# A hybrid attention layer on eight cores: column sums by an addition and four matmuls, the norm weight on VectorE, another order of loads, splits and half jobs

## The chip, the cores and the metric

The kernel runs on the 8 cores of one Trainium2 chip. No core waits for another; each reads the whole input and writes its own 256 rows of the output. The metric is device time in microseconds (us) of the slowest core.

## The reference, cut to what matters

One layer over a sequence of 2048 frames of width 1024 in float32:

```python
h = rms_norm(x, g_pre)
z = h @ w_in + b_in                       # q, k, v, gates, forget logits, merge gates
ya = swa_sink_attention(qa, ka, va) * silu(ga)      # 8 heads, 2 kv heads, window of 2 chunks
yb = forgetting_attention(qf, kf, vf, log_f) * silu(gf)   # 8 heads, causal, full length
merged = sigmoid(ma) * (ya @ w_br_a) + sigmoid(mb) * (yb @ w_br_b)
return x + rms_norm(merged @ w_out, g_post)
```

with `rms_norm(x, g) = x * rsqrt(mean(x*x) + 1e-6) * g`.

## The kernel before, in words

Each core owns two blocks of 128 frames (OWN = 256 rows, tiles 0 and 1; tile 2 is a halo) and computes keys and values of all 16 blocks by itself. Every matmul of the projections is done in float16 with a high and a low part of both operands, three products (high x high, high x low, low x high), so one "job" of a projection is 8 k-tiles x 3 = 24 matmuls. A weight panel is "split": ScalarE (ACT, or GpSimd for `pool_hi` panels) writes the high part (L1061, L918), VectorE the low part (`low_part`, L1240), for the `k` panels and `("v", 2)` GpSimd (L928, L930).

`Schedule` (L154 to L391) writes one list of steps by hand; each engine walks the same list and does its share, so an engine's order is the list's order and an instruction that waits holds up all behind it on that engine. Semaphores join the engines. The parts are:

1. **Start.** Tiles 0 and 1 of x (transposed, feature on partitions) need the RMS norm at once. ACT squares each half of a tile (L1030), VectorE reduces the squares over the k-tiles (L1248), TensorE sums over partitions with a matrix of ones in float32 (L1472), ACT takes the root (L1040), VectorE the reciprocal (L1253) and multiplies (L1276), ACT and VectorE make the high and low parts h_own (L1067, L1296). GpSimd has multiplied x by the norm weight meanwhile (L867, L875). The small constants `data` come glued to the first tile (`x_first`) and are copied out by GpSimd (L870). The first projections run pass by pass as operands arrive (`high_parts`, `low_rows`, `low_weights`, L1533).
2. **Projections of all blocks** in chunks of up to 4 tiles (L1516 values, L1523 keys and the core's own q). Later tiles get their row sums from a second, untransposed copy of x (`x_rows`, squared by ACT at L1035); the inverse norms go on a diagonal (L1265) and through TensorE (L1482), then VectorE multiplies (L1289). `between` spreads these stages over the jobs.
3. **The local branch's keys and values** (`ka`, three `va` jobs, L1520), each `va` evacuated by VectorE, ACT and VectorE in turn, and the first gates.
4. **Attention** of 8 heads, in the hand-written ORDER of L142: scores (L1598), bias and maximum (L1359), exp (L1108), transposes (L1646), high and low part of the probabilities (L1124, L1395), values (L1623), with gate and merge-gate jobs (L1523) as filler. Their panels use a ring of `RING = 3` places in SBUF; a split waits until the job that last read its place is done.
5. **The end.** Branch jobs `br` d = 0 to 7 (L1496, 24 matmuls) give the merged rows (VectorE L1225, L1230, ACT L1095, VectorE L1232), the output matmuls `out` k = 0 to 7 (L1661, 12 each) follow two jobs behind; then squares (L1143), mean, root, scaling (L1438) and residual (L1444), and four stores (L847).

All loads are issued from SP's queue, in the list's order, some behind a wait: weight panels into `WST = 3` stages (L771), w_out panels into `WST_OUT = 4` (L778), x (L755), rows (L761).

## Time and profile before

| | |
|---|---|
| median of 3 runs | 392.81 us (392.80 to 394.83) |
| the profiled execution, its own time | 395.53 us |
| its span on the slowest core (core 3) | 393.8 us; other cores 390.0 to 392.6 |
| TensorE matmul busy | 367.6 us, 93% of the span |
| VectorE / ScalarE / GpSimd busy | 260.2 / 210.7 / 88.5 us |
| moved by DMA | 59.99 MB |

A row of the timeline or of a group gives start, duration, engine, line, operation, output<-input, form and count; in brackets the idle time before it and what ended it. A row of the windows gives, for one stretch, busy time and instruction count of each engine, the granted TensorE clock (1.00 is 2.4 GHz, 0.50 is 1.2 GHz), the DMA share and GB/s. TensorE's float32 matmuls are recorded twice each.

### The profile page before, as it was taken

To read this page: it belongs to the slowest core of one execution; us is meant where nothing else is said; L and a number is where in the kernel's file an instruction comes from. 1 tells how busy PE (TensorE), PEld (TensorE's weight loads), DVE (VectorE), ACT (ScalarE), POOL (GpSimd) and SP (SyncE) were. 2 spreads that over 40 slices of the span, in tenths; PEclk is the share of its full clock that TensorE was granted. 3 is DMA by queue.
4 is the path that set the end of the run, shared out by engine and by line. 5 is a ranking of instruction groups with operands and counts; after the bars stand their busy time and mean duration, and the time that the engine had idled before them with its cause. 6 is when DMAs were issued, how large, how long until landed. Compare 5 with 4: busy or idle time off the path is not lost.

```text
span 393.8 us, 8162 instructions; the slowest of 8 cores (390.0 to 393.8 us)
## 1 busy us (share of the span) xinstructions
PE 367.6 (93%) x3101; PEld 284.3 (72%) x3101; DVE 260.2 (66%) x658; ACT 210.7 (54%) x447; POOL 88.5 (22%) x101
## 2 busy tenths in 40 slices
PE   1599799999999999999999899999999999899994
PEld 1478588556886468874588778888898888786651
DVE  2866866338463635453327477998899898677775
ACT  3575662725553453523335365676687668374623
POOL 3388300400431130402020014412222212100000
PEclk9999899999999999999999999999999999999998
DMA  7998976251246131110130545876755538857002
GB/s 178 309 331 270 251 252 218 55 213 55 105 163 226 43 109 54 55 55 0 37 45 13 151 123 209 240 205 192 215 153 176 178 92 263 277 188 284 7 0 107
DMA packets 18063, 59.99 MB, mean 152 GB/s; under 512 B 1994, under 2 KB 3434, under 8 KB 18026
## 3 DMA queue, kind: packets, MB, share of 16 engines
q1 hardware_dynamic: 18026, 59.48, 48.2%
q8 instruction: 25, 0.41, 0.5%
q14 instruction: 12, 0.10, 0.1%
HBM read 58.19 MB, written 1.28 MB: 151 GB/s over the span
## 4 chain that ended last, share of the span: by engine, by line
PE 70%; DMA 10%; DVE 9%; ACT 5%; issue 3%; SPq 2%; POOL 1%; DVEq 0%
PE bank L1523 33%; PE bank L1516 19%; DMA w_stage<-w_p 8%; PE bank L1496 5%; PE bank L1661 4%; PE bank L1598 3%; PE bank L1646 3%; DMA x_stage<-x_tiles 3%; DVE w_ring L1240 2%; DVE scores_odd L1359 1%; DVE probs_t L1395 1%; PE bank L1623 1%; ACT w_ring L1061 1%; PE bank L1482 1%; PE bank L1625 1%
## 5 line engine op out<-in xcount | busy, mean ns | idle before, releaser
L1523 PE MATMUL bank<-h_own,w_ring 128*128 128x256 f16 (+1 forms) x792 | 93.0, 274 | 1.6 <-issue 1.6
L1523 PEld LDWEIGHTS bank<-h_own,w_ring 128*128 128x128 f16 x792 | 76.3, 98 | 12.5 <-issue 1.7
L1516 PE MATMUL bank<-wv,h_chunks 128*128 128x260 f16 x672 | 78.3, 277 | 0.2 <-DVE h_chunks L1303 0.2
L1516 PEld LDWEIGHTS bank<-wv,h_chunks 128*128 128x128 f16 x672 | 66.4, 99 | 11.0 <-issue 0.4
L1523 PE MATMUL bank<-h_chunks,wk 128*128 128x512 f16 (+1 forms) x384 | 74.1, 352 | 0.0
L1523 PEld LDWEIGHTS bank<-h_chunks,wk 128*128 128x128 f16 x384 | 37.5, 98 | 33.9
L1240 DVE SCALAR_TENSOR_TENSOR w_ring<-w_stage,w_ring 128x1024 f16<-128x1024 f32 x42 | 51.7, 1231 | 7.4 <-ACT w_ring L1061 6.1
L1182 DVE SCALAR_TENSOR_TENSOR keys<-bank,bias,keys 64x512 f16<-64x512 f32 (+1 forms) x40 | 25.7, 643 | 45.4 <-ACT keys L988 44.9
L988 ACT ACTIVATE keys<-bank,bias 64x512 f16<-64x512 f32 (+1 forms) x40 | 23.8, 596 | 46.2 <-PE bank L1523 45.9
L918 POOL TENSOR_SCALAR w_ring<-w_stage 128x1024 f16<-128x1024 f32 x19 | 20.8, 1095 | 87.3 <-PE bank L1523 82.5
L1124 ACT ACTIVATE probs_t<-bank 128x512 f16<-128x512 f32 x40 | 23.6, 589 | 24.9 <-PE bank L1646 24.9
L981 ACT ACTIVATE values<-bank 128x256 f16<-128x256 f32 x32 | 12.2, 381 | 31.8 <-PE bank L1516 31.6
L1395 DVE SCALAR_TENSOR_TENSOR probs_t<-bank,probs_t 128x512 f16<-128x512 f32 x40 | 26.9, 683 | 2.9 <-ACT probs_t L1124 2.9
L897 POOL TENSOR_TENSOR h_chunks<-x_stage,h_chunks 128x2048 f16<-128x2048 f32 x5 | 20.4, 4073 | 34.1 <-ACT h_chunks L1081 34.1
L1289 DVE SCALAR_TENSOR_TENSOR x_stage<-x_stage,data,bank 128x256 f32<-128x256 f32 (+1 forms) x64 | 24.7, 457 | 0.1
L1061 ACT ACTIVATE w_ring<-w_stage 128x1024 f16<-128x1024 f32 x23 | 24.2, 1053 | 0.7 <-DMA w_stage<-w_p 0.4
L1170 DVE SCALAR_TENSOR_TENSOR forget_z<-bank,data 128x4 f32<-128x4 f32 x32 | 5.2, 163 | 29.0 <-ACT values L981 28.7
L1496 PE MATMUL bank<-y_t,w_ring 128*128 128x256 f16 x192 | 21.9, 273 | 0.6 <-DVE y_t L1427 0.6
L1598 PE MATMUL bank<-keys,q 128*128 128x128 f16 (+3 forms) x112 | 21.6, 296 | 0.4 <-DVE peak L1359 0.3
L906 POOL COPY q<-q 64x256 f16<-64x256 f16 x16 | 6.3, 395 | 68.5 <-ACT q L995 41.8
L1661 PE MATMUL bank<-w_out,merged 128*128 128x512 f16 x96 | 21.7, 379 | 0.0
L1496 PEld LDWEIGHTS bank<-y_t,w_ring 128*128 128x128 f16 x192 | 18.7, 98 | 4.1 <-ACT merge_gates L1017 0.8
(174 smaller groups left out, 558.9 us busy)
## 6 DMA issues: line engine op xcount, KB each, us to landing
w_stage<-w_p SPq DMA_DIRECT2D x44, 512.0 KB, 4.7
x_stage<-x_tiles SPq DMA_DIRECT2D x16, 512.0 KB, 6.0
c_row<-forget_c SPq DMA_DIRECT2D x8, 576.0 KB, 4.5
x_rows_early<-x_natural SPq DMA_DIRECT2D x8, 512.0 KB, 7.0
w_out_stage<-w_p SPq DMA_DIRECT2D x8, 512.0 KB, 5.9
x_rows<-x_natural SPq DMA_DIRECT2D x7, 512.0 KB, 8.0
c_row<-forget_c SPq DMA_DIRECT2D x8, 448.0 KB, 4.5
w_stage_early<-w_v SPq DMA_DIRECT2D x2, 520.0 KB, 9.0
```

Of the source, the lines that this page charges most:

```text
L988: ins = act.activation(k_st[rows, 2 * i + odd, cols], src[rows, 0:cols.stop - cols.start], ACT.Identity, bias=bias(b32, "kf", i, rows))
L1061: act.activation(w_parts(panel)[0], w_in_stage(panel), ACT.Copy, scale=SC_W).then_inc(w_hi, 1)
L1124: act.activation(pt[:, v % RING, 0, 0:n], tp[t % 2][:, 0:n], ACT.Copy, scale=SC_P).then_inc(pt_hi, 1)
L1182: ins = dve.scalar_tensor_tensor(out=k_st[other, 2 * i + odd, cols], in0=src[rows, 0:cols.stop - cols.start], scalar=bias(b32, "kf", i, ro ...
L1240: dve.scalar_tensor_tensor(out=w_parts(panel)[1], in0=w_in_stage(panel), scalar=SC_W, in1=w_parts(panel)[0], op0=ALU.mult, op1=ALU.subtrac ...
L1289: dve.scalar_tensor_tensor(out=x_k, in0=x_k, scalar=data[:, D_G + k:D_G + k + 1], in1=inverse, op0=ALU.mult, op1=ALU.mult).then_inc(normed ...
L1395: dve.scalar_tensor_tensor(out=pt[:, v % RING, 1, 0:n], in0=tp[t % 2][:, 0:n], scalar=SC_P, in1=pt[:, v % RING, 0, 0:n], op0=ALU.mult, op1 ...
L1496: ins = pe.matmul(dst[:, br * OWN:(br + 1) * OWN], w[a][:, br * PAIRS + k, :], y_t[:, b, br, k, :], start=i == 0, stop=i == len(todo) - 1)
L1516: ins = pe.matmul(dst[:, 0:2 * VP], h_of(c, a)[:, k, t * P:(t + 1) * P], wv16[:, b, k, 2 * g * VP:2 * (g + 1) * VP], **flags)
L1523: ins = pe.matmul(dst[:, 0:n_cols], w[a][:, k, :], h_of(c, b)[:, k, 0:n_cols], **flags)
L1598: ins = pe.matmul(to, q16[:, 1, part, h, cols], k_st[:, h, s0 * P:(s0 + b - a) * P], start=part == 0, stop=part == 1 and not mask)
L1661: ins = pe.matmul(out_bank[t][half][:, :], m16[:, a, k, t * P:(t + 1) * P], w_out16[:, k, b, half * D // 2:(half + 1) * D // 2], start=k = ...
```

## The change

What it does, part by part:

- **Column sums**: VectorE adds the two quarters of each half (one addition 128x256) in place of the reduction, and TensorE sums with four matmuls in place of two.
- **Norm weight** of tiles 0 and 1: by VectorE, two multiplications 128x512 for each tile, in place of GpSimd; `data` is a load of its own (256 columns) behind the two halves of the tile.
- **Order at the start**: panel 0's split behind the root, `norm` and `hilo` ahead of the low part of panel 0, panel 1's high part on GpSimd; the first jobs in smaller passes (one panel, 130 columns, at a time).
- **Queue**: x of piece 2 and panels 6 and 7 are issued ahead of the list, x of piece 3 behind the rows of `("sq", 2, 1)`; w_out panels 0 and 1 at the last bias, 2 and 3 at the splits of w_out 0 and 1, `x_own` and `g_post` at that of w_out 2.
- **Splits**: the one behind `ka` moves ahead of it, one moves from before the first scores to behind `("bias", 0, 1)`, one in chunk 1 by a job; a fourth place for panels is used once the rows of x are squared.
- **Halves**: three jobs near the end of attention are begun early: the last two merge-gate jobs with 12 of 24 matmuls, the first branch job with 18 of 24 (its two branches interleaved).
- **Tail**: for the second tile of rows both last k's of one half, then of the other; VectorE's instructions in another order.

```diff
-FIRST_JOBS = [("v", 0, 0), ("v", 1, 0), ("v", 0, 1), ("v", 1, 1)] + [("k", 0, j) for j in range(4)]
+PASSES = {("v", 0, 0): [(0, 0, 0), (0, 0, 1), (1, 0, None), (0, 1, 0), (0, 1, 1)],
+          ("v", 1, 0): [(0, 0, None), (0, 1, None), (1, 0, None)],
...
         add(("columns", 0))
-        split(("v", 0))
         job(("ss", 0))
         add(("root", 0))
+        split(("v", 0))
+        add(("norm", 0))
+        add(("hilo", 0))
+        add(("lo", ("v", 0)))
         split(("v", 1))
-        add(("norm", 0))
-        add(("lo", ("v", 0)))
-        add(("hilo", 0))
-        add(("high", ("v", 0, 0)))
-        add(("low_h", ("v", 0, 0)))
+        for _ in range(3):
+            add(("pass", ("v", 0, 0)))
...
-                if c == 1 and i in (0, 4):
+                if c == 1 and i in (1, 4):
                     split_ahead()
...
         add(("band",))
-        own_jobs(2 + FILL_FIRST)
+        split_ahead()
+        own_jobs(2 + FILL_FIRST, split_later=1)
...
-                        for j in {"YT": last[1:2], "y": last[2:3]}.get(kind, []):
+                            add(("job", last[1]))
                             self.jobs.append(todo.pop(0))
-                            add(("job", j))
+                            add(("first", last[2]))
+                        elif kind == "y":
+                            self.jobs.append(todo.pop(0))
+                            add(("job", last[2]))
+                            add(("first", ("br", 0)))
...
+                    if (kind, h, g) == ("PV", H - 1, SWA):
+                        add(("first", last[1]))
                     add((kind, h, g))
+                    if (kind, h, g) == ("bias", 0, 1):
+                        split_ahead()
...
-        self.pool_hi = [st[1] for st in self.steps[first:] if st[0] == "split" and st[1][0] in ("gate", "mg")]
+        self.pool_hi = [("v", 1)] + [st[1] for st in self.steps[first:] if st[0] == "split" and st[1][0] in ("gate", "mg")]
...
             load_x(0)
+            sp.dma_start(data[:, :], data_c).then_inc(consts_loaded, 16)
             load_w(0)
...
             load_rows(EARLY_X + 1)
+            load_x(2)
+            load_w(6)
+            load_w(7)
...
                     elif st[0] == "split" and st[1][0] == "wout":
+                        if st[1][1] < WST_OUT // 2:
+                            load_w_out(st[1][1] + WST_OUT // 2)
+                        if st[1][1] == WST_OUT // 2:
+                            sp.dma_start(x_nat[:, :, :], x_own.rearrange("(t p) d -> p t d", p=P)).then_inc(tail_loaded, 16)
+                            sp.dma_start(g_row[:, :], g_post).then_inc(tail_loaded, 16)
                         load_w_out(st[1][1] + WST_OUT)
...
-                    elif st[0] == "hilo" and st[1] + 2 < len(PIECES):
+                    elif st[0] == "hilo" and 4 <= st[1] + 2 < len(PIECES):
                         load_x(st[1] + 2)
                     elif st[0] == "sq":
                         load_rows(tiles_before(st[1]) + st[2] + 2)
+                        if st == ("sq", 2, 1):
+                            load_x(3)
...
-                        dve.tensor_reduce(x_sums[:, p, half, :], x_square[:, k_half(half), :].rearrange("p k n -> p n k"),
-                                          AX.X, ALU.add).then_inc(columns_summed, 1)
+                        squares = x_square[:, k_half(half), :]
+                        dve.tensor_tensor(x_sums[:, half, :, :], squares[:, 0:KT // 4, :], squares[:, KT // 4:KT // 2, :],
+                                          ALU.add).then_inc(columns_summed, 1)
+                    dve.wait_ge(consts_loaded, 16)
+                    for half in range(2):
+                        gain = data[:, D_G + half * KT // 2:D_G + (half + 1) * KT // 2]
+                        ins = dve.tensor_tensor(x_gain[:, p, k_half(half), :], xs[:, p, 0, k_half(half), :],
+                                                gain.unsqueeze(2).to_broadcast([P, KT // 2, P]), ALU.mult)
+                    ins.then_inc(x_gained, 1)
...
-                        ins = pe.matmul(dst[:, 0:P], ones[:, :], x_sums[:, p, half, :], start=half == 0, stop=half == 1)
+                        for i in range(2):
+                            ins = pe.matmul(dst[:, 0:P], ones[:, :], x_sums[:, half, i, :],
+                                            start=(half, i) == (0, 0), stop=(half, i) == (1, 1))
...
+            times_gain(0, 0)
+            times_gain(0, 1)
+            inverse_root(0)
+            plus_x(0, 0)
+            times_gain(1, 0)
+            plus_x(0, 1)
+            times_gain(1, 1)
+            inverse_root(1)
+            plus_x(1, 0)
+            plus_x(1, 1)
```

## Rows read from the trace of the kernel before

**Rows 1.** Windows of core 3: three stretches, busy time of each engine.
```profile
43.00:46.00 3.00, 1.13 (x8) 0.95 (x9) 2.89 (x8) 2.44 (x5) 0.00 (x0) 0.99 0.83 229
46.00:54.00 8.00, 8.00 (x59) 6.41 (x58) 6.81 (x13) 2.56 (x3) 0.00 (x0) 0.79 0.92 287
54.00:210.00 156.00, 156.00 (x1129) 110.95 (x1127) 75.03 (x178) 69.84 (x115) 31.60 (x27) 1.00 0.30 97
```

**Rows 2.** Span and granted clock of the second slowest core.
```profile
core 1: 392.6 us, clock 0.998
```

**Rows 3.** Waits of TensorE on core 3: total, times, longest.
```profile
PE bank L1533 <- ACT h_own L1067: 4.5, 2, 4.1
PE bank L1482 <- DVE diagonal L1265: 1.9, 1, 1.9
PE bank L1523 <- issue: 1.6, 1, 1.6
PE bank L1623 <- DVE probs_t L1395: 1.1, 1, 1.1
...
PE bank L1496 <- DVE y_t L1427: 0.6, 1, 0.6
```

**Rows 4.** TensorE's timeline of core 3, start.
```profile
13.64 3.65 PE L1533 MATMUL bank<-wv,h_own 128*128 128x260 f16 x16 [4.07 <-ACT h_own L1067]
17.07 1.06 PE L1472 MATMUL bank<-x_sums,ones 128*128 128x128 f32 x4
...
22.01 6.37 PE L1533 MATMUL bank<-wv,h_own 128*128 128x260 f16 x56 [0.43 <-ACT h_own L1067]
```

**Rows 5.** Timeline of core 3, start: VectorE and GpSimd.
```profile
13.24 2.15 POOL L875 TENSOR_TENSOR x_gain<-x_stage,data 128x1024 f32<-128x1024 f32 x1 [3.36 <-DMA x_stage<-x_tiles]
...
14.75 1.98 DVE L1248 TENSOR_REDUCE x_sums<-x_square 128x128 f32<-128x512 f32 x2
...
18.57 0.96 DVE L1253 RECIPROCAL bank<-x_inverse 128x128 f32<-128x128 f32 x1 [0.70 <-ACT x_inverse L1040]
...
19.63 1.29 DVE L1276 TENSOR_TENSOR bank<-x_gain,bank 128x512 f32<-128x512 f32 x2
```

**Rows 6.** VectorE, end stretch: a split's low part beside GpSimd, an addition 128x256.
```profile
327.65 1.62 DVE L1240 SCALAR_TENSOR_TENSOR w_ring<-w_stage,w_ring 128x1024 f16<-128x1024 f32 x1 [0.23 <-POOL w_ring L918]
...
352.13 0.42 DVE L1230 TENSOR_TENSOR merged_f<-branch_products 128x256 f32<-128x256 f32 x1
```

**Rows 7.** Timeline of core 3, 24 to 52 us: two splits ahead of the stall.
```profile
33.48 1.06 ACT L1061 ACTIVATE wk<-w_stage 128x1024 f16<-128x1024 f32 x1 [4.12 <-DMA w_stage<-w_p]
...
42.90 1.23 DVE L1240 SCALAR_TENSOR_TENSOR w_ring<-w_stage,w_ring 128x1024 f16<-128x1024 f32 x1
```

**Rows 8.** Timeline of core 3 around the three va jobs.
```profile
222.43 1.23 DVE L1240 SCALAR_TENSOR_TENSOR w_ring<-w_stage,w_ring 128x1024 f16<-128x1024 f32 x1
```

**Rows 9.** VectorE before the first output matmuls and at the last merge.
```profile
342.22 1.23 DVE L1240 SCALAR_TENSOR_TENSOR w_ring<-w_stage,w_ring 128x1024 f16<-128x1024 f32 x1 [1.44 <-ACT w_ring L1061]
343.36 0.48 DVE L1419 TENSOR_SCALAR y_gated<-bank,bias_half 128x256 f32<-128x256 f32 x1
...
383.39 0.43 DVE L1232 SCALAR_TENSOR_TENSOR merged<-merged_f,merged 128x256 f16<-128x256 f32 x1 [0.48 <-ACT merged L1095]
```

**Rows 10.** The same low part on core 1.
```profile
341.08 1.22 DVE L1240 SCALAR_TENSOR_TENSOR w_ring<-w_stage,w_ring 128x1024 f16<-128x1024 f32 x1 [2.14 <-ACT w_ring L1061]
```

**Rows 11.** TensorE of core 3: last turn of attention, first output matmuls.
```profile
342.36 0.60 PE L1651 MATMUL bank<-ident,y_natural 128*128 128x128 f32 x4
...
354.02 2.75 PE L1661 MATMUL bank<-w_out,merged 128*128 128x512 f16 x12
```

**Rows 12.** SP's queue of core 3 at the end.
```profile
327.48 22.04 SPq L771 DMA_DIRECT2D w_stage<-w_p  x6
```

**Rows 13.** Landing times of the w_out panels and of all weight panels.
```profile
DMA to landing us min/median/max: 3.7/5.9/10.0
...
DMA to landing us min/median/max: 3.5/4.7/17.6
```

More of the change, by code:

```diff
@@ L240, in __init__ @@
         split(("v", 3))
-        add(("high", ("v", 0, 1)))
-        add(("low_h", ("v", 0, 1)))
+        for _ in range(3):
+            add(("pass", ("v", 0, 1)))
         add(("norm", 1))
@@ L387, in __init__, with build @@
         self.mg = [j for j in self.jobs if j[0] == "mg"]
-        self.ring_job = {}
-        for p, r in self.ring.items():
-            self.ring_job[r] = self.job_no[("va", 2) if p[0] == "va" else p]
+        last_square = max(i for i, st in enumerate(self.steps) if st[0] == "sq")
+        self.place_of, self.freed_by, taken = {}, {}, {r: None for r in range(RING)}
+        for p in self.ring:
+            if RING not in taken and self.steps.index(("split", p)) > last_square:
+                taken[RING] = None
+            r = min(taken, key=lambda q: -1 if taken[q] is None else taken[q])
+            self.place_of[p], self.freed_by[p] = r, taken[r]
+            taken[r] = self.job_no[("va", 2) if p[0] == "va" else p]
+        self.tiles_squared = sum(st[0] == "sq" for st in self.steps)
 PLAN = Schedule()
-def build(nc, x_first, x_tiles, x_natural, x_own, w_v, w_p, shape_c, rel_c, offsets, g_post, out):
+def build(nc, x_tiles, x_natural, x_own, w_v, w_p, data_c, shape_c, rel_c, offsets, g_post, out):
     plan = PLAN
@@ L703, in w_parts, with wait_place @@
                 return [w_out16[:, panel[1], part, :].rearrange("p (k n) -> p k n", n=P) for part in range(2)]
-            return [w_ring[:, plan.ring[panel] % RING, part, :, :] for part in range(2)]
+            if plan.place_of[panel] == RING:
+                return [w_spare[:, part, :, :] for part in range(2)]
+            return [w_ring[:, plan.place_of[panel], part, :, :] for part in range(2)]
+        def wait_place(eng, panel):
+            if panel in plan.ring and plan.freed_by[panel] is not None:
+                eng.wait_ge(projected, plan.freed_by[panel] + 1)
+            elif panel in plan.ring and plan.place_of[panel] == RING:
+                eng.wait_ge(squared, plan.tiles_squared)
         def panel_of(job):
@@ L838, in _ @@
                         sp.wait_ge(biased, NG * H)
[L839 removed]
+                        for k in range(WST_OUT // 2):
                             load_w_out(k)
[L841 to L842 removed]
             for t in range(2):
@@ L1508, in project @@
                     wait_h(pe, piece_of(CHUNKS[c][-1]))
-                else:
+                elif j not in begun:
                     wait_h(pe, piece_of(1))
-                for i, (k, a, b) in enumerate(todo):
+                at, end = begun.get(j, 0), len(todo) if to_end else len(todo) // 2
+                begun[j] = end
+                for i in range(at, end):
+                    k, a, b = todo[i]
                     flags = dict(start=i == 0, stop=i == len(todo) - 1)
```

201 lines of the change are left out of this document (99 added, 102 removed), and 2 rows, old and new, of the table PASSES.

## The prediction, made before the changed kernel ran

> **What bounds the kernel now.** I read the windows first. TensorE is the bound: it is busy 156 of 156 us from 54 to 210 us [rows 1], so time won ahead of that stretch moves everything behind it forward, and only TensorE's idle time can be won. VectorE is next, 260.2 us in all. Next I read TensorE's waits by length [rows 3] and, for each wait that the change touches, the timeline around it. There are four places.
>
> Start: the first weight matmuls begin at 13.64 us after a wait of 4.07, and TensorE runs without a gap from 22.01 us [rows 4]. What ends the last wait is the second tile's chain: x lands just before 13.24, reduction 14.75 to 16.73, sum on TensorE 17.07 to 18.13, reciprocal 18.57, multiplication 19.63 [rows 4, 5].
>
> The stall at 43 us: TensorE waits 1.9 us for the diagonal of piece 3 [rows 3] and does 1.13 us of work between 43 and 46 us; behind the gap core 3's granted clock is 0.79 over 8 us, the lower level for part of it [rows 1].
>
> The va jobs at 223 us: 1.6 us, named "issue" [rows 3]; it is a bank that VectorE frees late.
>
> The end of attention: 1.1 us for the low part of the probabilities and 0.6 for y_t [rows 3].
>
> **The change, part by part.**
>
> *Column sums and norm weight.* Four reductions of 0.99 us (two in 1.98 [rows 5]) become four additions 128x256, at 0.42 each by the nearest row [rows 6]: 2.3 us less on VectorE. Four multiplications 128x512 come to it, at 0.65 each by the two in 1.29 [rows 5]: 2.6 more. VectorE's work stays; its order decides. For the second tile the second addition can follow the second square, so the sum is ready near 14.95 instead of 16.73, 1.8 us earlier. VectorE then has the weight (1.29) and panel 1's low part (1.23, as [rows 8]) ahead of the reciprocal: 17.5 at the earliest. TensorE has two more float32 matmuls: two take 1.06 us [rows 4], so four take up to 2.1, and ahead of them stand the passes of the first job, 16 in 3.65 us, 228 ns each, against 114 in the saturated stretch (6.37 / 56) [rows 4]. These passes start some 1.5 us earlier than 13.64, since the first tile's chain loses one reduction for one addition (0.6), panel 1's high part no longer stands in ACT's way (1.06, as [rows 7]): they end near 15.8, the sum near 17.7, the root at 18.1. The reciprocal comes at 18.1 instead of 18.57, gain 0.5; at TensorE's full pace it comes at 17.5, gain 1.1. I take 0.8. The ends are -0.5 (all four matmuls at the slow pace behind late passes, and `data` late: its 128 KB stand in front of panel 0 and the second tile) and 1.5. The reciprocal's gain is TensorE's at 22.01.
>
> GpSimd now works beside VectorE at 11.6 to 12.7 us, and no longer at 13.24 to 15.39 (2.15 [rows 5]). A low part beside GpSimd took 1.62 us instead of 1.23 [rows 6, 8], so this trades 0.4 against 0.4; I count nothing. The Trainium skill, "Perfetto Trace Analysis", Optimizing Scalar/DVE Operations, says that GpSimd and VectorE share an SBUF port, so that moving work between those two might not help. The trace agrees, by that 0.4 us; by the rule alone the start would gain 0.4 and not 0.8.
>
> *Smaller passes.* 32 more matmuls of half width; two halves cost about what one did, and TensorE is idle around them. Nothing; if the cover is gone, 0.3 us.
>
> *Queue.* Panel 7 (k 3) is issued ahead of x of piece 3. Today ACT waits 4.12 us for it, until 33.48 [rows 7], and stands in front of piece 2's high part and the squares of piece 3; and a low part of 1.23 us at 42.90 stands in front of the reciprocal of piece 3 [rows 7]. The change takes 1 MB from in front of panel 7, 3.6 us at the 287 GB/s of the busy stretch [rows 1], and moves the next split behind one more job. Together these give 3 to 4 us to a chain that is 1.9 late. I count 1.8: the rest is slack, less the 0.8 by which TensorE now comes earlier. x of piece 3 comes later, but is wanted only behind this stall. What is late next: the first ring panel, now behind x of piece 3. Ends 0.5 and 1.9. With the gap gone the low clock behind it goes too: on core 3, 8 us at 0.79 is 1.7 us [rows 1]. Core 1 has the gap without the low clock and spans 392.6 us [rows 2], so for the slowest core this is worth 1.2 at most.
>
> *Split behind ka.* The low part at 222.43, 1.23 us [rows 8], stands between `ka` and the first `va` on VectorE. It moves ahead of `ka`, where VectorE waits for TensorE. Gain 1.2 of the 1.6. The split moved behind the second bias takes 1.23 from in front of the first bias: 0.3 more, the small wait for the peak. Together 1.5; ends 0.8 and 1.9. The fourth place frees splits that did not hold TensorE: nothing.
>
> *Halves.* 12 matmuls (1.3 us at 0.11 [rows 4]) fill the wait of 1.1 and 18 of the branch job fill 0.6: 1.7 by TensorE's account. But VectorE bounds this stretch. From the turn (342.36 to 342.96 [rows 11]) it runs y, high, low, four splits, merge without a pause to the first output matmul at 354.02 [rows 11], and the last merge ends at 383.82 [rows 9], 0.2 before the matmul that needs it. So what the halves fill comes back as a wait at the first `out`. What moves this chain is its start: y at 343.36 waits for the low part at 342.22, itself 1.44 late behind its panel [rows 9], which 3.5 MB of w_out, x_own and g_post precede. Only 1 MB precedes it now. On core 3 that gives 0.4 (y can start at 342.96), on core 1, whose low part comes 2.14 late and ends at 342.30 [rows 10], about 1.1 (0.7 more lateness, the turn as far ahead); the half job ahead of the values delays the chain by 0.2 (1.3 for 1.1). I take 0.9 for the slowest core. Against it: w_out panel 2 is now issued only when SP's six panel loads end, 349.52 [rows 12], and VectorE wants its low part near 355.1 (the first merge is done some 0.5 before 354.02, one ring panel of 1.2 comes first), with ACT's 1.06 ahead of that: it must land by 354.0, 4.5 us after issue. Landings were 3.7 to 10.0, median 5.9 [rows 13]; the queue is emptier now: 5.0, so 0.5 lost. Net 0.4; ends -1.4 and 1.7. The merge's period has slack for panels 3 to 7.
>
> *Tail.* VectorE is busy without a break from the first mean to the last residual, and no instruction is taken away: nothing. Ends -0.2 and 0.5.
>
> **Sum.** 0.8 + 1.8 + 1.5 + 0.4 = 4.5 us. For the profiled execution, 395.53 us by its own time (span 393.8 and 1.7 around it), core 1 gives 392.6 + 1.7 - 4.5 = 389.8. That execution lies 2.7 above the median of the runs shown, 392.81; against the median I forecast 392.8 - 4.5 = **388.3 us**.
>
> **Rivals.**
>
> *A. More is won.* VectorE's chain at the end is less tight than I read it, the halves count in full (1.7 instead of 0.4), the start gives 1.5 and the clock goes too (0.5 on average). For: most other cores have a shorter wait for y_t. Against: 0.2 us of slack at the last merge [rows 9]. Time 392.8 - 7.0 = 385.8.
>
> *B. The wins eat each other.* TensorE comes earlier and finds diagonal, row squares or the first ring panel late by DMA: the stall at 43 shrinks to half (0.9), the start gives nothing, the end loses 0.5. The va part alone stands: 392.8 - 1.9 = 390.9.
>
> *C. Slower: w_out panel 2.* It is issued at 349.5, and ACT and VectorE are in-order: each us that it lands after 4.5 us costs a us, as VectorE's chain has no slack. The gains without the 0.5 are 5.0, so this decides from a landing of 9.5 us; at 13.6, between the slowest w_out panel and the slowest panel of all (10.0 and 17.6 [rows 13]), it costs 9.1: 392.8 - 5.0 + 9.1 = 396.9. Against: the slow landings had megabytes in front.
>
> *D. The clock at the start.* The four float32 matmuls and the passes all run at the slow pace, and the second tile's chain ends later than now, -0.5, with all else as summed: 389.6. The Trainium skill, "TensorE: Matmul & The Clock Gate", Part 1, has the array at half clock until it has been busy for a while. The trace has 228 ns against 114 for the same matmul [rows 4], though the granted clock reads 1.00.
>
> **How the numbers follow.** Forecast 0.50 (386.8 to 389.8), A 0.18, B 0.16, C 0.06, D 0.10. The range leaves out C and the outer ends of A and B: 385.0 to 391.3. A measurement of this kernel can tell about 0.5%, 2.0 us, from no change; the bound is 390.85. Faster: 0.50 + 0.18 + 0.10, and 0.07 of B's 0.16: 0.85. Same: 0.09 of B and 0.01: 0.10. Slower 0.05.
>
> **What would show it.** Weight matmuls from 12.1 instead of 13.64 and saturated near 21.2; no wait at L1482 over 0.3 us and the clock 1.00 behind it; the wait before the first gate job under 0.5; no wait for the probabilities' low part at L1623, but a new one of about 1 us before the first output matmul, for the merge. Wrong would be: a wait on `w_out_stage` over 1 us, a wait of ACT on the first ring panel that reaches TensorE, or TensorE free of waits at the first `out`, which would make A right.

## The result and the profile after

The changed kernel takes 397.53 us (median of 4 runs, 396.26 to 398.49) where the kernel before takes 392.81. The ratio is 1.0106, with a 95% interval of 1.0079 to 1.0133: **slower by 1.1%**, where 1.1% faster was forecast. In the profiled execution (396.26 us) the cores differ by 5.5 us:

```profile
core 4: 394.4 us, clock 0.992
core 5: 388.9 us, clock 0.997
```

Below, "core mean" is the mean span of a kernel's 8 cores. In experiment 6, the changed kernel once more beside the kernel before, it rose by 1.4 us over the runs, from 390.5 to 391.9; the slowest core rose by 2.7, from 392.0 to 394.7. So about half of the slowest core's loss is one that some cores have and others not.

TensorE's waits on core 4 by length (the view of [rows 3]; line numbers are those of the changed kernel):

```profile
PE bank L1714 <- DVE merged L1261: 3.9, 2, 3.3
PE bank L1730 <- DMA rel<-rel: 2.2, 1, 2.2
PE bank L1555 <- DVE w_ring L1269: 0.9, 1, 0.9
PE bank L1587 <- issue: 0.3, 1, 0.3
```

The two waits that the change was to remove are gone: the one for the diagonal (1.9) does not appear, the "issue" wait before the gate job is 0.3 instead of 1.6. But two long ones are new: 2.2 us for `rel`, a table of 41 KB, and 3.9 for `merged`.

**The front.** TensorE's timeline on core 4, to set beside [rows 4]:

```profile
11.06 1.05 PE L1612 MATMUL bank<-wv,h_own 128*128 128x130 f16 x8 [4.03 <-ACT h_own L1096]
15.09 1.44 PE L1527 MATMUL bank<-x_sums,ones 128*128 128x128 f32 x8
20.39 6.39 PE L1612 MATMUL bank<-wv,h_own 128*128 128x260 f16 x64 [0.85 <-ACT h_own L1096]
29.42 1.15 PE L1730 MATMUL bank<-rel 32*8 32x320 f32 x2 [2.21 <-DMA rel<-rel]
```

The start came off better than forecast: weight matmuls from 11.06 (13.64 before), the saturated ones from 20.39 (22.01 before). Then TensorE, in order, stops before the small matmul on `rel`. SP's queue shows why. The changed kernel issues two tiles of x and panels 6 and 7 ahead of it:

```profile
8.63 1.08 SPq L787 DMA_DIRECT2D x_stage<-x_tiles  x2
9.75 1.37 SPq L803 DMA_DIRECT2D w_stage<-w_p  x2
11.16 0.68 SPq L834 DMA_DIRECT2D rel<-rel  x1
```

Before, `rel` was issued at 8.2 us, ahead of all four, landed 15.5 us later at 23.7, and was wanted at 28.7: nobody saw it. The rows of before (core 3) are its issue, its landing and TensorE's matmul on it; the fourth row is what TensorE of the changed kernel (core 4) does just ahead of its wait:

```profile
L798 SPq DMA_DIRECT2D rel<-rel x1: 641/641/641, 8.2 to 8.2; - x1
DMA to landing us min/median/max: 15.5/15.5/15.5
28.73 0.70 PE L1679 MATMUL bank<-rel 32*8 32x320 f32 x2
26.61 0.60 PE L1538 MATMUL bank<-diagonal,ones 128*128 128x256 f32 x2
```

Now it lands 18.2 us after 11.16, at 29.4, and is wanted at 27.2. The windows of core 4 show the second half of the damage (columns as in [rows 1]; the clock is the third number from the end):

```profile
22.00:43.00 21.00, 18.79 (x159) 15.18 (x158) 11.39 (x26) 14.13 (x26) 16.96 (x15) 0.92 0.83 275
43.00:46.00 3.00, 3.00 (x28) 2.57 (x26) 2.89 (x9) 1.19 (x3) 0.00 (x0) 1.00 1.00 363
210.00:230.00 20.00, 19.69 (x205) 16.55 (x203) 11.94 (x30) 10.47 (x20) 3.05 (x6) 1.00 0.35 110
347.00:380.00 33.00, 29.62 (x213) 20.39 (x211) 23.12 (x37) 14.51 (x19) 0.00 (x0) 1.00 0.63 207
```

Behind the wait the granted clock is 0.92 on average, so part of the stretch ran at 1.2 GHz: from the first key job to the first value job of chunk 1 it takes 11.7 us on core 4, and 10.5 on core 5, whose clock stays at 1.00. From 43 to 46 us TensorE is busy all 3.00 us (1.13 before), and from 210 to 230 us 19.69 (18.43 before), as forecast. From 347 to 380 us TensorE is idle for 3.4 us; in the trace of before (core 3) it was busy all the time:

```profile
347.00:380.00 33.00, 33.00 (x246) 23.83 (x245) 26.69 (x40) 17.20 (x22) 0.00 (x0) 1.00 0.36 128
```

**The end.** SP on core 4, then what waits for it on ScalarE, VectorE and TensorE:

```profile
320.83 1.13 SPq L810 DMA_DIRECT2D w_out_stage<-w_p  x2
322.00 24.40 SPq L803 DMA_DIRECT2D w_stage<-w_p  x6
346.44 2.27 SPq L810 DMA_DIRECT2D w_out_stage<-w_p  x4
```

```profile
349.79 1.04 ACT L1090 ACTIVATE w_ring<-w_stage 128x1024 f16<-128x1024 f32 x1
354.65 1.06 ACT L1090 ACTIVATE w_out<-w_out_stage 128x1024 f16<-128x1024 f32 x1 [3.82 <-DMA w_out_stage<-w_p]
```

```profile
355.74 1.23 DVE L1269 SCALAR_TENSOR_TENSOR w_out<-w_out_stage,w_out 128x1024 f16<-128x1024 f32 x1 [3.65 <-ACT w_out L1090]
```

```profile
359.14 2.75 PE L1714 MATMUL bank<-w_out,merged 128*128 128x512 f16 x12 [3.28 <-DVE merged L1261]
```

Read from the bottom: TensorE waits for `merged`, whose merge on VectorE stands behind the low part of w_out panel 2, which waits for ScalarE, which waits for the DMA. The panel is issued at 346.44 and lands at 354.65, 8.2 us later; ScalarE was free at 350.83. It is rival C's chain, at a middling size. The windows of core 4 show what the DMA engines did meanwhile (the last two numbers are their share and GB/s):

```profile
335.00:340.00 5.00, 5.00 (x59) 4.58 (x57) 3.66 (x11) 2.81 (x5) 0.61 (x1) 1.00 0.00 0
345.00:350.00 5.00, 5.00 (x46) 4.49 (x47) 4.48 (x7) 2.21 (x4) 0.00 (x0) 1.00 0.58 169
350.00:355.00 5.00, 4.90 (x34) 3.04 (x32) 1.57 (x2) 1.18 (x2) 0.00 (x0) 1.00 1.03 317
```

For 5 us nothing moved, while panel 2 stood in the program behind SP's waits. Then six panels of 0.52 MB (two for the ring, from 344.76, and w_out 2, 4, 3 and 5) were issued within 4 us. From 345 to 355 us 2.4 MB moved; the ring panels and panel 2 are 1.6 of it, and the other 0.8 went to the panels issued behind panel 2. It shared the engines with them.

On the first chip of the experiments cores 4 to 7 ran at a lower clock in all runs, those of the kernel before too, and in one run of experiment 2 the other four did as well, so there only the spans of cores 0 to 3 are compared, without that run. Every other comparison is the time against that of the kernel before on the same chip.

### The profile page after: what moved, and what is told of

Same layout as the page of the kernel before. It is cut to its first block, busy times and chain, and to the rows that moved or that the text cites. A ratio compares the mean times of both kernels' runs of the same rounds, so it can differ in the third digit from the quotient of the medians.

```text
span 394.4 us, 8247 instructions; the slowest of 8 cores (388.9 to 394.4 us)
## 1 busy us (share of the span) xinstructions
PE 368.1 (93%) x3141; PEld 286.1 (73%) x3141; DVE 261.1 (66%) x662; ACT 209.5 (53%) x445; POOL 87.5 (22%) x100
## 4 chain that ended last, share of the span: by engine, by line
PE 66%; DVE 16%; DMA 7%; issue 4%; ACT 3%; SPq 3%; DVEq 0%; ACTq 0%
PE bank L1587 35%; PE bank L1580 19%; DMA rel<-rel 5%; PE bank L1614 3%; DVE probs_t L1433 3%; PE bank L1699 3%; PE bank L1651 2%; DMA w_out_stage<-w_p 2%; DVE w_ring L1269 2%; DVE scores_odd L1397 1%; SPq L803 1%; ACT w_ring L1090 1%; DVE branch_products L1254 1%; DVE w_out L1269 1%; PE bank L1676 1%
## 5 line engine op out<-in xcount | busy, mean ns | idle before, releaser
L1587 PE MATMUL bank<-h_own,w_ring 128*128 128x256 f16 (+1 forms) x648 | 76.6, 275 | 0.6 <-ACT gate_z L1042 0.6
L1580 PE MATMUL bank<-wv,h_chunks 128*128 128x260 f16 x672 | 76.6, 274 | 0.0
L1587 PEld LDWEIGHTS bank<-h_own,w_ring 128*128 128x128 f16 x648 | 62.4, 98 | 10.2 <-issue 0.8
L1269 DVE SCALAR_TENSOR_TENSOR w_ring<-w_stage,w_ring 128x1024 f16<-128x1024 f32 x34 | 41.6, 1225 | 5.1 <-ACT w_ring L1090 4.2
L1433 DVE SCALAR_TENSOR_TENSOR probs_t<-bank,probs_t 128x512 f16<-128x512 f32 x40 | 26.9, 682 | 3.6 <-ACT probs_t L1153 3.6
L949 POOL TENSOR_SCALAR w_ring<-w_stage 128x1024 f16<-128x1024 f32 x15 | 16.7, 1113 | 25.0 <-DMA w_stage<-w_p 14.5
L1090 ACT ACTIVATE w_ring<-w_stage 128x1024 f16<-128x1024 f32 x19 | 20.0, 1052 | 0.3
L1714 PEld LDWEIGHTS bank<-w_out,merged 128*128 128x128 f16 x96 | 9.1, 98 | 14.8 <-issue 5.2
L1612 PE MATMUL bank<-wv,h_own 128*128 128x130 f16 (+1 forms) x128 | 13.2, 267 | 5.5 <-ACT h_own L1096 4.9
```

Source lines behind the costliest of these rows:

```text
L1090: act.activation(w_parts(panel)[0], w_in_stage(panel), ACT.Copy, scale=SC_W).then_inc(w_hi, 1)
L1269: dve.scalar_tensor_tensor(out=w_parts(panel)[1], in0=w_in_stage(panel), scalar=SC_W, in1=w_parts(panel)[0], op0=ALU.mult, op1=ALU.subtrac ...
L1433: dve.scalar_tensor_tensor(out=pt[:, v % RING, 1, 0:n], in0=tp[t % 2][:, 0:n], scalar=SC_P, in1=pt[:, v % RING, 0, 0:n], op0=ALU.mult, op1 ...
L1580: ins = pe.matmul(dst[:, 0:2 * VP], h_of(c, a)[:, k, t * P:(t + 1) * P], wv16[:, b, k, 2 * g * VP:2 * (g + 1) * VP], **flags)
L1587: ins = pe.matmul(dst[:, 0:n_cols], w[a][:, k, :], h_of(c, b)[:, k, 0:n_cols], **flags)
L1714: ins = pe.matmul(out_bank[t][half][:, :], m16[:, a, k, t * P:(t + 1) * P], w_out16[:, k, b, half * D // 2:(half + 1) * D // 2], start=k = ...
```

## The experiments

**1 to 4, the two suspects.** The first edit moves one line up in SP's queue, the second puts the loads at the end back, the third is both, and the fourth is the kernel before with `rel` alone moved back.

```diff
+            sp.dma_start(rel[:, :], rel_c).then_inc(rel_loaded, 16)
             load_x(2)
             load_w(6)
             load_w(7)
-            sp.dma_start(rel[:, :], rel_c).then_inc(rel_loaded, 16)
```

```diff
-                        if st[1][1] < WST_OUT // 2:
-                            load_w_out(st[1][1] + WST_OUT // 2)
-                        if st[1][1] == WST_OUT // 2:
-                            sp.dma_start(x_nat[:, :, :], x_own.rearrange("(t p) d -> p t d", p=P)).then_inc(tail_loaded, 16)
-                            sp.dma_start(g_row[:, :], g_post).then_inc(tail_loaded, 16)
                         load_w_out(st[1][1] + WST_OUT)
...
-                        for k in range(WST_OUT // 2):
+                        for k in range(WST_OUT):
                             load_w_out(k)
+                        sp.dma_start(x_nat[:, :, :], x_own.rearrange("(t p) d -> p t d", p=P)).then_inc(tail_loaded, 16)
+                        sp.dma_start(g_row[:, :], g_post).then_inc(tail_loaded, 16)
```

> The changed kernel with one line moved: the load of rel (41 KB) is issued ahead of load_x(2), load_w(6) and load_w(7) again. Theory R (the late rel costs the time at the front): TensorE's wait at the rel matmul, 2.2 us on the changed kernel's slowest core, goes, and so does the lower granted clock from 22 to 43 us (0.92; 96 k matmuls in 11.8 us instead of 10.7), so 393.5 to 395.5 us, 2 to 4 less than the changed kernel's 397.5. Rival S (the wait is only cover for something behind it, the x or k panels of the same transfers): the wait moves to another line and the time stays at 397.5. Rival T (the low clock has another cause): only the 2.2 us come back, 395.3, and the clock from 22 to 43 us stays near 0.92.

> The changed kernel with the loads of w_out, x_own and g_post at the end put back as before: four w_out panels and the two others at the last bias, ahead of the ring panels of the branch jobs. Theory W (w_out panel 2 is late): the waits of TensorE for merged, 3.9 us on the slowest core and 2.2 to 3.1 on the others, shrink to under 1, and the last ring panel is late by 1.4 to 2.1 again, which costs 0.5 to 1: 394 to 395.5 us. Rival (VectorE's chain from y to the merges sets this wait, whatever panel 2 does): the wait for merged stays at 2 or more and the time at 397.5.

> Both edits together: rel issued early, w_out queue as before. If the two are separate and add, 397.5 - 3 - 2.5 = 392 us, and 389 if the lower clock at other places goes with them. If the forecast of the other terms was right (start 0.8, stall 1.8, va 1.5, end 0.4 or a little less), it should come to 388 to 389.5. Rival (a third loss that I have not seen): 393 or more, no better than the kernel before.

> The kernel before with the load of rel alone moved behind the two tiles of x of piece 2 and panel 6 (behind load_w(6)), with nothing else of the change. Theory R: rel lands 3 to 5 us later, TensorE reaches its matmul at 28.0 to 28.7 us and waits 0 to 1.5 us for it: 392.8 to 394.5. If the wait does not appear, the place in the queue costs the kernel before nothing, and the cost in the changed kernel needs TensorE's earlier arrival or panel 7 in front as well.

Measured, mean span of cores 0 to 3 over 6 runs each (7 of the kernel before, 5 of w_out as before): before 392.8 us, `rel` early 392.0, w_out as before 391.8, both 389.5, the kernel before with `rel` late 393.2. Both together win 3.3 us against the kernel before; singly they win 0.8 and 1.1. The fourth differs from before by 0.3 us, and in its profile no core waits for `rel`: on core 1 it lands at 26.9 us and is wanted at 27.9. So three of the four transfers in front (two tiles of x and panel 6) are not enough in a kernel whose start is not shortened. The expected times are those of the slowest core and can't be set beside these means, so the three kernels of experiments 1 to 3 ran again elsewhere, with the changed kernel.

**5 and 6, both edits and the changed kernel side by side.**

> The same kernel as with both edits (rel issued early, w_out queue as before), on another chip and beside the changed kernel itself. On the cores of the undisturbed half of the first chip it was 3.3 us shorter than the kernel before (means over cores 0 to 3: 389.5 against 392.8). Theory: 388.5 to 390 us where the kernel before has 392.8, 8 less than the changed kernel. If one of the losses is seen only on a disturbed chip, less.

> The changed kernel as it is, a control on the same chip: 396 to 398.5 us again, with waits at rel of 1 to 2.2 us and for merged of 2 to 3.9, and with the slowest core's clock at 0.985.

Measured: both edits 390.60 us, ratio 0.9923 (0.9898 to 0.9949); the changed kernel 396.97, ratio 1.009 (1.0054 to 1.0126). The changed kernel came as expected; both edits missed the 388.5 to 390 expected by 0.6. The two edits of the queue are worth 1.7%, 6.4 us, and with them the rest of the change is faster than before, by 0.8%.

**7 and 8, each edit alone, again.**

> The changed kernel with rel issued early, once more, since half of the first chip was disturbed. The two edits together are worth 1.7% (1.009 and 0.9923 beside each other). Theory R (late rel and the lower clock behind it are the larger part): ratio to the kernel before 0.998 to 1.002, 2.5 to 4 us less than the changed kernel, and no core with a granted clock under 0.98 from 22 to 43 us. Rival (the low clock of the slowest cores comes from the end of the kernel): ratio 1.004 or more.

> The changed kernel with the queue of w_out as before and rel late, once more. Theory W: the waits for merged of 2 to 4 us go and a wait of 0.9 to 1.2 for the branch panel stays: ratio 0.999 to 1.004, that is 2 to 3.5 us less than the changed kernel. If the two edits add, the ratios of this run and of the one with rel early leave about 1.009 + 0.9923 = 2.001 as their sum.

Measured: `rel` early 1.0009 (0.9992 to 1.0025), so 0.8% less than the changed kernel; w_out as before 1.0022 (1.0008 to 1.0036), 0.7% less. The sum of the two ratios is 2.003, against 2.001 if they add. TensorE's waits on core 0 with `rel` early, then with both edits:

```profile
PE bank L1714 <- DVE merged L1261: 2.4, 2, 1.8
PE bank L1538 <- DVE diagonal L1303: 0.9, 1, 0.9
PE bank L1555 <- DVE w_ring L1269: 0.9, 1, 0.9
```

```profile
PE bank L1552 <- DVE w_ring L1266: 1.2, 1, 1.2
PE bank L1535 <- DVE diagonal L1300: 0.9, 2, 0.6
PE bank L1711 <- DVE merged L1258: 0.3, 1, 0.3
```

Each edit takes away its own wait and no other. For the clock, the profiles of all cores count. In the three profiles with `rel` behind panel 7 (the changed kernel twice, and w_out as before), 23 of 24 cores wait 0.9 to 2.9 us at `rel`, and 11 of 24 have 0.92 from 22 to 43 us; the length of the wait doesn't say which (2.4 and 2.6 us without a fall, 1.7 with one, though none of the four waits under 1.7 has one). In the nine profiles of experiments 5, 7, 9 to 12 and 14 to 16, with `rel` ahead of all three loads, no core of 72 waits there or falls below 1.00. So the waits and the low clock of this stretch go with one cause, the place of `rel`. It also makes the cores unequal: over the runs the slowest core lies 2.9 to 3.2 us above the core mean in the changed kernel, 1.2 with both edits.

**9 and 10, two terms of the sum undone,** each on top of both edits: the half jobs, and the split ahead of `ka`.

```diff
                             add(("job", last[1]))
                             self.jobs.append(todo.pop(0))
-                            add(("first", last[2]))
...
-                            add(("first", ("br", 0)))
...
-                    if (kind, h, g) == ("PV", H - 1, SWA):
-                        add(("first", last[1]))
```

```diff
-                if p[0] != "ka" and i < n - split_later:
+                if i < n - split_later:
                     split_ahead()
...
         add(("band",))
-        split_ahead()
```

> Both edits, and the three half jobs at the end taken out again (each job runs whole behind its wait). Theory of the prediction (VectorE's chain sets this stretch, the halves only fill TensorE's waits): the waits of 1.1 us for probs_t and 0.6 for y_t come back, the one for merged or for the ring panel shrinks by as much, and the time moves by less than 0.5 us. Rival A (the halves count in full): 1.7 us slower than with both edits alone.

> Both edits, and the split that the change puts ahead of ka put back behind it (ahead of the first va on VectorE). Theory: the wait of 1.6 us before the first gate job comes back where the changed kernel has 0.3, and the time is 1.2 us longer than with both edits alone. Rival (another wait there takes its place): less than 0.5 us.

Measured: without halves 0.9934 (0.9908 to 0.9959), so 0.1% or 0.4 us more than both edits, inside the uncertainty, with core means of 387.3 and 387.5. The waits of 1.1 us for `probs_t` and 0.2 to 1.7 for `y_t` are back, the 0.9 to 1.2 for `w_ring` and the 0.3 for `merged` are gone: waits changed their names. Rival A's 1.7 us falls. With the split behind `ka` 0.9962 (0.9945 to 0.9979), 0.4% or 1.5 us more than both edits, with core means of 388.8 and 387.5. The wait named "issue" is 1.6 on all 8 cores again, 0.3 with both edits, and the row of core 0 has 1.26 us less of TensorE than the one of both edits, shown under it:

```profile
210.00:230.00 20.00, 18.43 (x191) 15.22 (x189) 11.92 (x30) 10.36 (x20) 4.08 (x7) 1.00 0.40 135
```

```profile
210.00:230.00 20.00, 19.69 (x202) 16.33 (x201) 12.56 (x31) 10.36 (x20) 3.85 (x6) 1.00 0.47 140
```

**11, the stall at 43 us undone,** on top of both edits.

```diff
             load_w(6)
+            load_x(3)
             load_w(7)
...
-                if c == 1 and i in (1, 4):
+                if c == 1 and i in (0, 4):
...
-                        if st == ("sq", 2, 1):
-                            load_x(3)
```

> Both edits, and the two moves for the stall at 43 us undone: x of piece 3 is issued ahead of panel 7 (k 3), and the split behind job 1 of chunk 1 goes back behind job 0. Theory of the prediction: the wait for the diagonal of piece 3, 0.8 us with both edits, is 2 to 3.5 again, since TensorE now comes 0.8 to 1.6 earlier; time 1.5 to 2 us longer than with both edits, more on cores where the clock falls behind the gap. Rival (the chain of piece 3 is bound by something else, as the 0.8 that stayed suggests): under 0.7 us.

Measured: 0.9989 (0.9966 to 1.0012), 0.66% or 2.6 us more than both edits. The wait for the diagonal is 1.9 to 2.1 on all 8 cores, and behind it the clock falls on three of them (0.84 from 43 to 54 us on core 0, TensorE's wait first):

```profile
PE bank L1534 <- DVE diagonal L1299: 1.9, 1, 1.9
```

```profile
43.00:54.00 11.00, 10.83 (x81) 8.92 (x82) 8.84 (x19) 3.89 (x6) 0.00 (x0) 0.84 0.73 240
```

**12, three w_out panels early.** Panel 2 at the last bias; 3 behind it at the first w_out split; `x_own` and `g_post` at the third, as in the change. `rel` early.

```diff
-                        if st[1][1] < WST_OUT // 2:
-                            load_w_out(st[1][1] + WST_OUT // 2)
-                        if st[1][1] == WST_OUT // 2:
+                        if st[1][1] == 0:
+                            load_w_out(3)
+                        if st[1][1] == 2:
...
-                        for k in range(WST_OUT // 2):
+                        for k in range(3):
                             load_w_out(k)
```

> The changed kernel with rel issued early and three w_out panels at the last bias instead of two; panel 3 is issued at the first w_out split and x_own and g_post at the third. Panel 2 is then there in time, and 1.5 MB less stands in front of the last ring panel than with all four and the two others. Theory: no wait for merged over 0.3 and the wait for the branch panel down from 0.9 to 1.2 to under 0.9: 0 to 0.7 us better than both edits, so a ratio of 0.990 to 0.9925. Rival (panel 3 is now the late one, 8 us after its issue): a wait for merged of 1 us or more returns and the ratio is 0.995 or more.

Measured: 389.44 us, ratio 0.991 (0.9889 to 0.993), the best version so far, with core mean 386.9. No wait for `merged` is over 0.3, and that for `w_ring` is 0.9 on every core. Its lead over both edits (0.9923) is inside the uncertainty.

**13 to 16, what is left of `rel` and of the start,** each on top of kernel 12: `rel` between panels 6 and 7; the column sums as reductions with two matmuls; panel 1's high part back on ScalarE; the norm weight back on GpSimd.

```diff
-            sp.dma_start(rel[:, :], rel_c).then_inc(rel_loaded, 16)
             load_x(2)
             load_w(6)
+            sp.dma_start(rel[:, :], rel_c).then_inc(rel_loaded, 16)
             load_w(7)
```

```diff
-                        dve.tensor_tensor(x_sums[:, half, :, :], squares[:, 0:KT // 4, :], squares[:, KT // 4:KT // 2, :],
-                                          ALU.add).then_inc(columns_summed, 1)
+                        dve.tensor_reduce(x_sums[:, half, 0, :], squares.rearrange("p k n -> p n k"),
+                                          AX.X, ALU.add).then_inc(columns_summed, 1)
...
-                        for i in range(2):
-                            ins = pe.matmul(dst[:, 0:P], ones[:, :], x_sums[:, half, i, :],
-                                            start=(half, i) == (0, 0), stop=(half, i) == (1, 1))
+                        ins = pe.matmul(dst[:, 0:P], ones[:, :], x_sums[:, half, 0, :], start=half == 0, stop=half == 1)
```

```diff
-        self.pool_hi = [("v", 1)] + [...
+        self.pool_hi = [...
...
```

```diff
+            pool.tensor_tensor(x_gain[:, 0, :, :], xs[:, 0, 0, :, :],
+                               data[:, D_G:D_G + KT].unsqueeze(2).to_broadcast([P, KT, P]), ALU.mult).then_inc(x_gained, 1)
...
-                        ins = dve.tensor_tensor(x_gain[:, p, k_half(half), :], xs[:, p, 0, k_half(half), :],
-                                                gain.unsqueeze(2).to_broadcast([P, KT // 2, P]), ALU.mult)
```

> The kernel with rel issued early and three w_out panels at the last bias (ratio 0.991), with rel moved behind x of piece 2 and panel 6 but still ahead of panel 7: 0.5 MB less in front of it than in the changed kernel. At the 330 to 345 GB/s of the stretch from 22 to 32 us 0.5 MB is 1.5 us, and the waits behind all three loads were 0.9 to 2.9 us. Theory (bytes in front set the landing): waits of 0 to 1.4 us, a lower clock on few cores or none, ratio 0.992 to 0.996. Rival (any place behind x of piece 2 is as late): waits of 1.5 us or more and a ratio of 0.999 or more.

> The same kernel (0.991), with the column sums as before: each half of the squares is reduced whole, and two float32 matmuls sum them instead of four. Theory of the prediction (the additions win VectorE time of 0.6 us per half, the two more matmuls cost less than that): 0.3 to 1 us slower at the first saturated matmul, ratio 0.992 to 0.994. Rival D (the float32 matmuls cost what the additions win): within 0.001 of 0.991.

> The same kernel (0.991), with the high part of panel 1 back on ScalarE. Theory: ScalarE runs it in 1.06 us in front of the first tile's high parts, so the first weight matmul begins up to 1 us later; VectorE's low part beside GpSimd takes 1.23 again instead of 1.8. Net 0 to 0.6 us slower: ratio 0.991 to 0.9935.

> The same kernel (0.991), with the norm weight applied by GpSimd again (2.15 us for a tile) behind the high part of panel 1 for the second tile. Theory: the second tile's weighted x is ready at 16 us or later, and what is multiplied by the reciprocal at 18 us does not wait for it, but GpSimd beside VectorE stretches VectorE's work by 0.4 us or so: 0 to 0.8 us slower, ratio 0.991 to 0.994. Rival (VectorE's 2.6 us of multiplications were in the way of the reciprocal): faster, ratio under 0.990.

Measured, in this order: 0.9893 (0.9866 to 0.992), 0.9915 (0.9882 to 0.9949), 0.9899 (0.9879 to 0.9919), 0.99 (0.9876 to 0.9924). None can be told from kernel 12 (0.991), and with three or four runs each the intervals are too wide to decide between the theories and their rivals. `rel` behind panel 6 is waited for by five cores, 0.4 to 1.2 us, and one of them (a wait of 0.7) shows 0.92 behind it: with panel 7 in front too, 23 of 24 cores wait, and 0.9 to 2.9. That no time is lost with it I had not expected. The three parts of the start move TensorE's first key job (27.9 us in kernel 12, core mean) to 28.3, 27.8 and 28.4, and then the differences vanish: the first `va` matmul stands at 214.4, 214.5 and 214.4, against 214.5.

This table is worked out from the profiles: the mean over 8 cores of the time at which TensorE begins each kind of job, and of the span. "Scores" is the first scores of the local branch.

```
                        first key  chunk 1  first va  scores  first out  last out   span
before                     29.3     40.0     217.0    235.8    351.7     385.3     391.5
changed                    29.8     41.1     216.3    233.1    348.8     385.6     391.8
both edits                 27.9     38.4     214.4    231.3    347.4     381.5     387.7
  without halves           27.4     37.9     214.1    230.9    347.5     381.1     387.4
  split behind ka          27.8     38.3     214.2    232.3    348.1     382.1     388.4
  stall undone             27.5     38.6     216.6    233.4    349.6     383.6     389.8
three w_out panels         27.9     38.4     214.5    231.3    346.7     380.7     387.0
  reductions               28.3     38.8     214.4    231.2    346.7     380.8     387.1
  norm weight on GpSimd    28.4     38.9     214.4    231.3    346.6     380.6     386.8
```

## Why the prediction was wrong

**The step that failed first is one that isn't there.** The part on the queue says what panel 7 and x of piece 3 gain, and that x of piece 3 comes later; it doesn't say what the entries that were passed lose. The diff moves three loads (four transfers) ahead of `rel`. I asked who waits for the loads that move, not who waits for the one that is moved past. The trace of before has a landing at 23.7 for a need at 28.7, 5.0 us of slack. The start takes 1.5 of it (the need is at 27.2 now), and the landing moves by 5.7, to 29.4, about what the 2.1 MB that passed cost at the 332 GB/s that core 3 moved from 22 to 32 us in the trace of before (6.3); 5.7 + 1.5 - 5.0 is the wait of 2.2. All of this could be worked out beforehand. Price by experiments 5 to 8: 0.8 to 1.0%, 3 to 4 us for the slowest core and 1.9 to 2.5 for the core mean, each taken through the kernel before on the same chip. No rival held it.

**The landing of w_out panel 2 was mis-sized.** The step put 0.5 us, from a landing of 5.0 after issue against one that is in time up to 4.5. Issue, chain and price for each us beyond were right (rival C), the landing was 8.2: 3.7 beyond, 3.3 measured. "The queue is emptier now" was true until 344 us, and false from then on, since what SP holds back comes out all at once. Four w_out panels go out in 2.3 us, with two ring panels just ahead. [Rows 13]'s median of 5.9 mixes places: in the trace of before the four panels issued together at 323.65 us, with nothing just ahead, land 4.7, 6.8, 7.8 and 10.0 us after their issue, the four issued later 5.3, 6.5, 4.5 and 3.7. Panel 2 is now the third load of such a burst, and 8.2 is near the 7.8 of the third there. Price by experiments 5 to 8: 0.7 to 0.9%, 2.7 to 3.4 us net of what the new queue wins. The text's own sign of being wrong, a wait on `w_out_stage` over 1 us, is what the profile shows, with 3.82. That rival C's time, 396.9, lies near the 397.5 measured is luck: C has 9.1 us from this chain alone, from a landing of 13.6, and nothing from `rel`.

**Start, 0.8 us.** The first key job comes 1.4 us earlier with both edits, more than the term, within its ends. The reciprocal stands at 16.97 on core 4, for 17.5 at best in the text: panel 1's low part started at 15.36, since both additions and the weight's multiplications followed without a pause. But experiments 14 to 16 show that 0.4 us at the start is worth nothing at the first `va`: the wait for the diagonal takes it up. So rival B's mechanism is real, and start and stall should have been one term. The smaller passes were not tried alone.

**Stall, 1.8 us.** Start and stall together: the first `va` comes 2.6 us earlier with both edits, and 0.8 + 1.8 is 2.6. Undone by itself the stall costs 2.6, and the first `va` comes 2.2 later. My reading is that the early start goes with it into the wait, and the clock falls on three cores; the two shares were not measured apart. "No wait over 0.3" was too hopeful: 0.3 to 1.4 is left on most cores.

**Split behind ka, 1.5 us.** From `va` to the first scores 1.9 us less with both edits; undone, the split ahead of `ka` costs 1.2 of these 1.9, as the text has it, and 1.5 us of time. This part is right in place and size. The split moved behind the second bias (0.3 in the text) was not tried alone.

**Halves and the chain's start, 0.9 us.** That the halves fill waits which come back is right: to the first output matmul they win 0.5 us (116.1 from the first scores, 116.6 without them), and from there to the last TensorE takes 34.1 instead of 33.6. The chain's earlier start came too: with the new queue the same stretch takes 115.5 (experiment 7) and 115.4 (experiment 12) instead of 116.1, that is 0.6 to 0.7. Against the kernel before, where it takes 115.9, only 0.4 to 0.5 of it is left; where the rest went no run shows. What I had not placed is the branch job's wait of 0.9 to 1.2 us for its panel's low part, while the wait for the merge, for which the text had about 1 us, is 0.3. Nor does VectorE run from y to the first merge without a pause, as the text says. On core 3 of before it waits for ScalarE ahead of two of its instructions there, and 0.48 us inside the merge:

```profile
345.32 0.69 DVE L1427 TENSOR_TENSOR y_t<-y_gated,y_t 128x512 f16<-128x512 f32 x1 [0.70 <-ACT y_t L1136]
346.63 2.54 DVE L1240 SCALAR_TENSOR_TENSOR w_ring<-w_stage,w_ring 128x1024 f16<-128x1024 f32 x2 [0.61 <-ACT w_ring L1061]
```

So the chain is one of VectorE and ScalarE in turn.

**Tail, nothing.** From the last output matmul to the end of the span there are 6.2 us in the kernel before, in the changed kernel and with both edits: right, though no run undid the tail's order alone.

**Against the median, and the sum.** At the first scores 4.5 us are won with both edits and in the span 3.8, yet the ratio of 0.9923 is 3.0 us. The profiled execution of before has a core mean of 391.5, its runs 390.3 to 390.5: a sum made on that profile carries 1 us too much, though the text moved it to the median. The forecast without the queue at the end was 4.1; less 1.0 that is 3.1, and 3.0 were measured. That it comes so close is in part luck: 4.5 us were won ahead of the scores where 4.1 were forecast, and 0.7 of them lost behind. The other two steps make the rest: 0.4 forecast for the queue at the end and nothing for `rel`, and 6.4 lost by both.

**The clock.** Rival D (slow passes at the start) didn't decide anything. The Trainium skill, "TensorE: Matmul & The Clock Gate", Part 1, has the clock return to half after TensorE has been idle; the trace agrees in kind, with 0.92 behind 11 of the 23 waits at `rel` and 0.84 behind 3 of the 8 stalls in experiment 11, and the other waits have no fall behind them. The text priced the low clock only where a wait goes. A new wait brings it as well. The late w_out panel did so too: in the three profiles that have it without experiment 2's edit (the changed kernel twice, and `rel` early), 5 of 24 cores show 0.96 from 340 to 380 us, each behind a wait for `merged` of 2.5 to 2.7 us in one piece; the other 19, with waits of 1.2 to 3.3, do not. Core 2 of the changed kernel, for the stretch shown above for core 4:

```profile
347.00:380.00 33.00, 30.44 (x203) 19.83 (x201) 23.43 (x39) 14.92 (x20) 0.00 (x0) 0.95 0.58 191
```

## What to carry to other kernels

When an entry of a queue is moved forward, list every entry that it passes, small ones above all, with the time at which each landed and the time at which its reader wanted it; if the change makes the reader earlier, take that off the slack too. A load put behind a waiting queue is issued together with all that waits there: price its landing by its place among the loads issued together, as an earlier burst in the trace shows it, not by the median landing. And a gain ahead of a wait for another chain is worth only what that chain gains.

## What the hardware showed that I had not expected

Behind a wait of 0.9 to 2.9 us the granted clock fell on 11 of 23 cores, at the same place of the same program, and the wait's length did not tell which: of the 19 that waited 1.7 us or more 11 fell and 8 did not. So one late load costs the slowest of eight cores 3 to 4 us and the average core 1.9 to 2.5.

GpSimd beside VectorE can cost more than the 0.4 us of the prediction. In experiment 16 GpSimd multiplies a tile by the norm weight while VectorE makes a low part; without GpSimd beside it (experiment 15, the last row) the same low part takes 1.23 us, so here it costs 1.1:

```profile
12.24 1.90 POOL L917 TENSOR_TENSOR x_gain<-x_stage,data 128x1024 f32<-128x1024 f32 x1 [0.30 <-DMA x_stage<-x_tiles]
```

```profile
12.93 2.31 DVE L1278 SCALAR_TENSOR_TENSOR wv<-w_stage_early,wv 128x1040 f16<-128x1040 f32 x1
```

```profile
12.01 1.23 DVE L1269 SCALAR_TENSOR_TENSOR wv<-w_stage_early,wv 128x1040 f16<-128x1040 f32 x1
```

On core 4 of the changed kernel the same low part runs beside GpSimd's high part of panel 1:

```profile
11.34 1.06 POOL L949 TENSOR_SCALAR wv<-w_stage_slots 128x1040 f16<-128x1040 f32 x1 [3.13 <-DMA w_stage_slots<-w_v]
11.65 1.83 DVE L1269 SCALAR_TENSOR_TENSOR wv<-w_stage_early,wv 128x1040 f16<-128x1040 f32 x1
```

In both cases the loss, 1.1 and 0.6 us, is a little less than the time that GpSimd's instruction still had to run when VectorE's began, 1.2 and 0.75. Two cases are no rule, but they say more than a fixed 0.4.

The Trainium skill, "Perfetto Trace Analysis", Optimizing Scalar/DVE Operations, says that the two share an SBUF port and that moving work between them might not help; the trace agrees, 2.31 against 1.23.
